# Token-major z, skip and gated row in the second phase, sums of squares on ScalarE, and a new order of seam loads and first gate products

### Which function is being tuned?

```
h = RMSNorm(x) @ w_in  ->  u | v | g | z (1024 each) | xBC (1536) | dt (16)
gMLP:  a = u * (W_s @ LayerNorm(v) + b) * silu(g)         per 128-token chunk, W_s block-lower-triangular
conv:  xs, B, C = silu(causal depthwise conv, width 4, of xBC)
SSD:   y = scan over chunks with decay exp(dt * A), state 128 x 64 per head, 16 heads
       y = y + xs * d_skip                                (the skip)
       b = RMSNorm(y * silu(z)) * norm_w                  (the gated row; the mean of squares is over 1024 channels of a token)
out = RMSNorm(x + [a | b] @ w_out)
```

### What was edited?

- Second phase: z is made with tokens on partitions (x as the stationary operand, the weights moving), in as many products as before for whole tiles. The skip goes into the PSUM bank of `inner` ahead of the intra-chunk products, with xs stationary and the diagonal matrix moving. VectorE adds the state part (`y_mid`) and, in a further operation on bf16 in SBUF, multiplies by silu(z). TensorE turns the finished row; VectorE copies the first half out of PSUM, ScalarE the second.
- `gram` and `diag` are gone; ScalarE squares the row and accumulates (1024 wide) in `rstd2`.
- First phase: in blocks after the first, `mix(0)` comes after the first projection block of step 1. In block 0, stores of hidden rows and loads of x are issued up to one step earlier.
- Seam: the second half of w_out is loaded by GpSimd's queue after the decayed x of tile 1; the second half-block of xBC (`sp_half(1)`) is loaded after the rows of tile 2.

```diff
for kk in range(8):
-                        ins = nc.tensor.matmul(R2[:, zb % 2 * 512:zb % 2 * 512 + 512], lhsT=Wz[:, kk, zb * 128:(zb + 1) * 128], rhs=xT[1][:, kk, :],
-                                               start=(kk == 0), stop=(kk == 7))
+                        ins = nc.tensor.matmul(R2[:, zb % 2 * 512:zb % 2 * 512 + 512], lhsT=xT[1][:, kk, zb // 2 * 128:zb // 2 * 128 + 128],
+                                               rhs=Wz[:, kk, zb % 2 * 512:zb % 2 * 512 + 512], start=(kk == 0), stop=(kk == 7))
                     z_full.inc(ins)
...
-                for h in range(8):
-                    block(Wx, CO[XS[h][0]], ld_wx[CO[XS[h][0]] // 2], x_full)
-                    if h == 1:
-                        pe_actot(m, wait_ring())
-                    if h == 3:
-                        pe_agT(m, wait_ring())
-                    block(Wg, h, ld_wg[h // 2], g_full)
-                    block(Wu, h, ld_wu[h // 2], u_full)
-
+                def mix(h):
                     pe.wait_ge(*xh_done(m))
...
                     mix_full.inc(ins)
+
+                for h in range(8):
+                    block(Wx, CO[XS[h][0]], ld_wx[CO[XS[h][0]] // 2], x_full)
+                    if m > 0 and h == 1:
+                        mix(0)
+                    if h == 1:
+                        pe_actot(m, wait_ring())
+                    if h == 3:
+                        pe_agT(m, wait_ring())
+                    block(Wg, h, ld_wg[h // 2], g_full)
+                    block(Wu, h, ld_wu[h // 2], u_full)
+
+                    if m == 0 or h > 0:
+                        mix(h)
                     if len(XS[h]) == 2:
...
                             act.wait_ge(mix_full, 64)
-                            silz_ready.inc(nc.scalar.activation(out=silz0[:, zb, :], in_=R2[:, zb % 2 * 512:zb % 2 * 512 + 512], func=AF.Silu))
+                            silz_ready.inc(nc.scalar.activation(out=xh1[:, zb // 2, zb % 2 * 512:zb % 2 * 512 + 512], in_=R2[:, zb % 2 * 512:zb % 2 * 512 + 512], func=AF.Silu))
             conv_out(106)
             conv_out(107)
...
                         x_kept(1)
-                    if 2 <= h < 6 and m + 2 < NB and h - 2 < ntil(m + 2):
+                    if 1 <= m and 2 <= h < 6 and m + 2 < NB and h - 2 < ntil(m + 2):
                         h_row(4 * (m + 2) + h - 2)
-                        if 1 <= m and m + 3 < NB and h - 2 < ntil(m + 3):
+                        if m + 3 < NB and h - 2 < ntil(m + 3):
                             x_in(4 * (m + 3) + h - 2)
-                    if m == 0 and h >= 5:
-                        for i in ([h - 5] if h < 7 else [2, 3]):
+                    if m == 0:
+                        if 1 <= h < 5:
+                            h_row(7 + h)
+                        for i in ([], [], [], [], [0], [1, 2], [3], [])[h]:
                             x_in(12 + i)
...
             st_a(8, 7)
-            sp_half(1)
...
         aT = [sb("aT%d" % i, (128, 8, 256), BF16) for i in range(2)]
-        silz = [b[:].rearrange("p i n -> p (i n)").rearrange("p (k t) -> p k t", t=512) for b in (xh1, HN)]
+        silz = [xh1[:], HN[:]]
         diagD = sb("diagD", (128, 8, 128), BF16)
...
         ye = [sb("ye%d" % i, (128, 512), F32) for i in range(2)]
-        yb = [sb("yb%d" % i, (128, 512), BF16) for i in range(2)]
+        yb = [sb("yb%d" % i, (128, D), BF16) for i in range(2)]
         bT = [sb("bT%d" % i, (128, 8, 128), BF16) for i in range(2)]
...
+        def z_of(t):
+            if t < 4:
+                return [(1, zb) for zb in ((2, 3), (4, 5), (6,), (7,))[t]]
+            return [(t // 4 + 1, 2 * (t % 4) + b) for b in range(2) if t < 30]
+
         def h_add(n, g):
...
             def z_block(m, zb, B, read, b):
-                T, (xb, n) = ntok(m), z_buffer(m)
+                xb, n = z_buffer(m)
                 pe.wait_ge(ld_xT[xb], n)
...
                 for k in range(8):
-                    ins = nc.tensor.matmul(B[b][:, 0:T], lhsT=Wz[:, k, zb * 128:(zb + 1) * 128], rhs=xT[xb][:, k, 0:T], start=(k == 0), stop=(k == 7))
+                    ins = nc.tensor.matmul(B[b], lhsT=xT[xb][:, k, zb // 2 * 128:zb // 2 * 128 + 128], rhs=Wz[:, k, zb % 2 * 512:zb % 2 * 512 + 512],
+                                           start=(k == 0), stop=(k == 7))
                 z_full.inc(ins)
...
                 pe.wait_ge(*read_Y[0])
+                pe.wait_ge(diag_set, g + 1)
+                for q in range(4):
+                    k = 4 * g + q
+                    nc.tensor.matmul(R2[:, q * 128:(q + 1) * 128], lhsT=xbc[f % 2][:, k, 128 * r:128 * r + 128], rhs=diagD[:, k, :], start=(q == 0),
+                                     stop=False, skip_group_check=True)
                 pe.wait_ge(M_ready, 2 * t + g + 1)
...
                     ins = nc.tensor.matmul(R2[:, q * 64:(q + 1) * 64], lhsT=Mt[t % 2][:, hd_ * 128:(hd_ + 1) * 128],
-                                           rhs=xtok[f % 2][:, r, hd_ * 64:(hd_ + 1) * 64], start=True, stop=True)
+                                           rhs=xtok[f % 2][:, r, hd_ * 64:(hd_ + 1) * 64], start=False, stop=(q == 7), skip_group_check=True)
                 yd_full.inc(ins)
...
             def turn(t, g):
...
-                f, r = t // 2, t % 2
-                tk = slice(128 * r, 128 * r + 128)
-                pe.wait_ge(diag_set, g + 1)
-                pe.wait_ge(ydd_ready, 2 * t + g + 1)
+                pe.wait_ge(row_ready, 2 * t + g + 1)
                 for q in range(4):
-                    k = 4 * g + q
-                    nc.tensor.matmul(R2[:, q * 128:(q + 1) * 128], lhsT=diagD[:, k, :], rhs=xbc[f % 2][:, k, tk], start=(q == 0), stop=False,
-                                     skip_group_check=True)
-                for q in range(4):
-                    ins = nc.tensor.matmul(R2[:, q * 128:(q + 1) * 128], lhsT=yb[g][:, q * 128:(q + 1) * 128], rhs=identB[:], start=False, stop=(q == 3),
-                                           skip_group_check=True)
+                    c = 512 * g + q * 128
+                    ins = nc.tensor.matmul(R2[:, q * 128:(q + 1) * 128], lhsT=yb[t % 2][:, c:c + 128], rhs=identB[:], start=True, stop=True)
                 yT_full.inc(ins)
-                read_Y[0] = (b_ready, 2 * t + g + 1)
+                read_Y[0] = (bA_ready, t + 1) if g == 0 else (bB_ready, t + 1)
...
             def state(t):
...
-            def gram(t, b):
-                pe.wait_ge(b_ready, 2 * t + 2)
-                pe.wait_ge(*read_Q[b])
-                for k in range(8):
-                    ins = nc.tensor.matmul(Q[b][:, 0:128], lhsT=bT[t % 2][:, k, :], rhs=bT[t % 2][:, k, :], start=(k == 0), stop=(k == 7))
-                gram_full.inc(ins)
-                read_Q[b] = (diag_ready, t + 1)
-
             def out_a(t, c):
...
             def out_b(t, c):
                 pe.wait_ge(ld_wo[1], 32)
+                pe.wait_ge(bA_ready, t + 1)
+                pe.wait_ge(bB_ready, t + 1)
                 pe.wait_ge(*read_O[c])
...
                     turn(t, 0)
-                if t < 32 and t != 3:
-                    m, zb = (1, 2 * t + 2) if t < 3 else (t // 4 + 1, 2 * (t % 4))
-                    z_block(m, zb, P, read_P, 0)
-                    z_block(m, zb + 1, P, read_P, 1)
+                for m, zb in z_of(t):
+                    z_block(m, zb, P, read_P, zb % 2)
                 if t < 34:
...
                     out_a(t - 1, 1)
-                    gram(t - 1, 1)
                 if t < 32:
...
         def act_scan():
             def silu_z(m, zb, B):
-                T = ntok(m)
                 act.wait_ge(z_full, 8 * m + zb + 1)
-                act.wait_ge(b_ready, max(0, 8 * (m - 1)))
-                silz_ready.inc(nc.scalar.activation(out=silz[m % 2][:, zb, 0:T], in_=B[:, (zb % 2) * 512:(zb % 2) * 512 + T], func=AF.Silu))
+                act.wait_ge(row_ready, max(0, 8 * (m - 1)))
+                silz_ready.inc(nc.scalar.activation(out=silz[m % 2][:, zb // 2, zb % 2 * 512:zb % 2 * 512 + 512],
+                                                    in_=B[:, (zb % 2) * 512:(zb % 2) * 512 + 512], func=AF.Silu))
...
             def lexp(t, g):
...
             def rstd2(t):
                 src, dst, ready = sg2[t % 2], rs2[t % 2], rs2_ready
-                act.wait_ge(diag_ready, t + 1)
+                act.wait_ge(row_ready, 2 * t + 2)
                 act.wait_ge(xb_ready, max(0, 2 * (t - 1)))
+                act.wait_ge(act_own, act_own.inc(nc.scalar.activation(out=junkB[:], in_=yb[t % 2][:], func=AF.Square, accum_out=src)))
                 act.wait_ge(act_own, act_own.inc(nc.scalar.activation(out=dst, in_=src, func=AF.Ln, scale=1.0 / 1024, bias=epsc)))
                 ready.inc(nc.scalar.activation(out=dst, in_=dst, func=AF.Exp, scale=-0.5))
+
+            def b_half1(t):
+                act.wait_ge(yT_full, 2 * t + 2)
+                act.wait_ge(b_full, max(0, 2 * (t - 1)))
```

(58 more changed lines are left out.)

### What does the profiler show before the change?

How to read it: one execution, slowest core, us unless ns; L and a number is a source line. 1 busy time by engine, 2 the same in 40 slices (tenths; PEclk the granted TensorE clock), 3 DMA queues, 4 the chain that set the end, 5 groups by cost and what they waited for, 6 DMA issues and landing times.

```text
span 1141.1 us, 22748 instructions; the slowest of 8 cores (1126.8 to 1141.1 us)
## 1 busy us (share of the span) xinstructions
PE 1077.9 (94%) x6744; PEld 556.0 (49%) x6744; DVE 938.6 (82%) x1382; ACT 678.2 (59%) x1200; POOL 372.2 (33%) x321
## 2 busy tenths in 40 slices
PE   5998899999999999999999679999999999999986
PEld 4443444444444444444456334555555555555553
DVE  3588888988888898968898648888888888889886
ACT  5675748475574846546565445666666666666642
POOL 4513424233242333424435322222222222222350
PEclk9999999999999999999999879999999999999999
DMA  7999873545454453534782875656566777666754
GB/s 222 247 159 185 218 209 106 175 135 139 159 141 159 124 168 111 150 97 106 181 190 95 211 214 133 205 145 199 161 183 153 201 182 200 161 168 176 176 186 130
DMA packets 215894, 190.03 MB, mean 167 GB/s; under 512 B 87745, under 2 KB 190189, under 8 KB 213566
## 3 DMA queue, kind: packets, MB, share of 16 engines
q1 hardware_dynamic: 198766, 171.80, 54.2%
q0 software_dynamic: 17008, 16.78, 9.5%
HBM read 114.78 MB, written 70.41 MB: 162 GB/s over the span
## 4 chain that ended last, share of the span: by engine, by line
PE 80%; DVE 6%; ACT 4%; issue 4%; DMA 3%; SPq 1%; DVEq 0%; ACTq 0%; POOL 0%; POOLq 0%
PE R L687 28%; PE MO L1602 10%; PE MO L1593 10%; PE R L1494 8%; PE R L648 5%; PE R L649 5%; DVE acc L1035 3%; PE R L1515 2%; DMA XF<-rd 1%; PE R L1526 1%; PE R L1549 1%; PE R L1536 1%; PE R L1552 1%; PE R L1583 1%; PE MO L721 1%
## 5 line engine op out<-in xcount | busy, mean ns | idle before, releaser
L1035 DVE SCALAR_TENSOR_TENSOR acc<-raw,cst,acc 128x512 f32<-128x512 bf16 (+1 forms) x324 | 300.0, 928 | 47.3 <-ACT raw L843 19.1
L1156 POOL TENSOR_TENSOR aTr<-mx,ug 128x512 bf16<-128x512 f32 (+1 forms) x72 | 90.0, 1249 | 336.6 <-DVE mx L1064 302.2
L687 PE MATMUL R<-xT,Wx 128*128 128x512 bf16 (+1 forms) x864 | 192.5, 368 | 4.8 <-ACT raw L843 3.1
L1865 POOL TENSOR_TENSOR hTf<-hTf,cdp 128x1024 f32<-128x1024 f32 x31 | 59.0, 1903 | 320.1 <-ACT hTb L1683 320.1
L835 ACT ACTIVATE acc<-R,cst 128x512 f32<-128x512 f32 (+1 forms) x108 | 81.2, 752 | 110.8 <-PE R L687 109.6
L687 PE MATMUL R<-xT,Wg 128*128 128x512 bf16 (+1 forms) x576 | 130.7, 370 | 4.9 <-DVE VagA L944 4.1
L1593 PE MATMUL MO<-Wo,aT 128*128 128x512 bf16 x544 | 131.5, 386 | 0.7 <-DVE XR L1781 0.7
L687 PE MATMUL R<-xT,Wu 128*128 128x512 bf16 (+1 forms) x576 | 129.2, 367 | 0.0
L1602 PE MATMUL MO<-Wo,bT 128*128 128x512 bf16 x544 | 126.8, 379 | 0.0
L687 PEld LDWEIGHTS R<-xT,Wx 128*128 128x128 bf16 x864 | 79.6, 98 | 81.4 <-issue 5.9
L1676 ACT ACTIVATE Mt<-R 128x512 bf16<-128x512 f32 x136 | 77.0, 596 | 61.1 <-PE R L1515 60.8
(11 more groups left out here) (249 smaller groups left out, 1913.7 us busy)
## 6 DMA issues: line engine op xcount, KB each, us to landing
XF<-xp SPq DMA_DIRECT2D x32, 512.0 KB, 5.1
XR<-xp SPq DMA_DIRECT2D x32, 512.0 KB, 4.6
yp<-XR SPq DMA_DIRECT2D x32, 512.0 KB, 5.3
actd<-actb SPq DMA_DIRECT2D x96, 128.0 KB, 2.5
aT<-atd SPq DMA_DIRECT2D x17, 512.0 KB, 5.9
atd<-aTr SPq DMA_DIRECT2D x64, 128.0 KB, 3.5
xtd<-xT SPq DMA_DIRECT2D x8, 1024.0 KB, 7.6
xT<-xtd SPq DMA_DIRECT2D x8, 1024.0 KB, 6.6
```

The costliest lines, as they stand in the source:

```text
L687: ins = nc.tensor.matmul(P[:, 0:T], lhsT=W[:, kk, c * 128:(c + 1) * 128], rhs=X[:, kk, 0:T], start=(kk == 0), stop=(kk == 7))
L1035: ins = nc.vector.scalar_tensor_tensor(out=A, in0=src, scalar=cwb[:, p, k:k + 1], in1=A, op0=ALU.mult, op1=ALU.add)
L1156: aT_ready.inc(nc.gpsimd.tensor_tensor(out=aTr[h % 4][:, 0:T], in0=mx[:, h % 2, 0:T], in1=ug[h % 2][:, 0:T], op=ALU.mult))
L1865: hdec_ready.inc(nc.gpsimd.tensor_tensor(out=H, in0=H, in1=cd, op=ALU.mult))
```

### How long did it take before?

| | |
|---|---|
| time, median of 3 runs | 1143.58 us (1143.54 to 1167.55) |
| profiled execution | 1142.43 us |
| span of its slowest core | 1141.1 us (the cores: 1126.8 to 1141.1) |
| busy share of the span | TensorE 94%, VectorE 82%, ScalarE 59%, GpSimd 33% |
| first phase, 120 to 640 us | TensorE busy 505.6 of 520.0 us, clock 0.99 |
| seam, 640 to 660 us | TensorE busy 10.5 of 20.0 us, clock 0.72, 298 GB/s |
| seam, 660 to 680 us | TensorE busy 16.6 of 20.0 us, clock 0.76, 169 GB/s |
| second phase, 800 to 900 us | TensorE 100.0, VectorE 88.3, ScalarE 64.3, GpSimd 26.3 of 100 us, clock 1.00 |
| second phase, 1000 to 1100 us | TensorE busy 97.7 of 100 us, clock 1.00 |

### Faster or slower?

The kernel now needs 2.2% more time.

The changed kernel takes 1170.77 us (median; 1164.87 to 1172.12) beside 1143.56 us before: 1.022 times the time, 95% interval 1.0194 to 1.0247, or 27 us more.

What follows compares the result with a forecast made beforehand. The prediction took TensorE to bound the kernel in both phases. It summed 1143.6 - 7 (second phase) - 7 (seam) - 4 (first phase) = 1125.6 us and forecast 1126 us, range 1110 to 1143.

Steps and rivals of the forecast that it cites:

- Seam: Between the phases: loads moved behind the decay rows of tile 2 return about 7 us of TensorE's 8.2 us wait.
- the chance that the moved half-block would be waited for: At the seam: the half-block of xBC moved behind may itself be waited for; no size given.
- Second phase: Removing the self-product saves 0.44 us a tile, of which 0.2 us is left: 7 us over 34 tiles.
- The self-product's 0.44 us: Second phase: the only TensorE work removed, holding the engine 0.44 us a tile, 15 us over 34 tiles.
- the wait at the second turn: Second phase: TensorE's turn of the row's second half waits about 0.1 us.
- First turn: Second phase: turning the first half waits for the silu(z) product, out 0.3 to 0.4 us after GpSimd; about 1 us earlier start.
- ScalarE's extra 1.9 us a tile: Second phase: ScalarE's added square and copy, near 1.9 us a tile, just fit.
- First phase: Gating products wait 6.3 us in six, mostly ahead of the first step; moving that one back returns perhaps 4 us.
- The rival named: Second phase: GpSimd collision and ScalarE's later release lock tiles to about 14.5 us, giving 1150 us; no chance of its own.

### Why was the prediction wrong?

The forecast was 1126 us, a gain, within 1110 to 1143; measured were 1170.8 us, a loss of 27 us.

The main cause is the meeting of two loads at the seam. The transposing load of xBC's second half-block was moved behind other loads, and the second half of w_out was moved to 3.9 us after its start. The load held its queue for 26.8 us and landed after 36.0 us, and TensorE waited 23.8 us for it (8.6 to 22.5 us on the other cores). With the second half of w_out held back until that load had landed, and nothing else changed, the load took 12.1 us on the queue, TensorE waited 0.8 us (at most 2.2 us on any core), and the kernel took 1150.1 us, 20.7 us less. The 6.5 us that are left over the kernel before are the second phase, about 12 us longer, less about 5 us that the seam then gained. The Trainium skill, "DMA: Bandwidth & Descriptors", Queues, rings and completion order, states that each DMA engine round-robins between the queues with work for it, packet by packet. The trace agrees in that both queues went on moving data to the end, 0.60 MB on the load's queue and 0.59 MB on w_out's from 664 to 680 us; no run here shows the single turns, and sharing by itself does not say why the two together moved so little.

Point by point:

- **Seam, forecast to give back 7 us.** This is the step that failed most. The forecast read the old wait of 8.2 us for the decay rows rightly, and it vanished. It named the chance that the moved half-block would be waited for, but gave it no price and did not ask what it would share the DMA engines with. It also took the two moves as one. With either one undone more than 10 us of the loss was gone: with w_out put back the kernel took 1155.0 us, with the half-block's load put back 1156.3 and 1160.1 us. Without the overlap the seam, from the last u block to the first product with w_out, was 5 us shorter than before the change (31.2 against 36.3 us on the slowest core; 4 us in the mean of the cores). So the gain from the old wait was judged about rightly, and the price of the new one was missing.
- **Second phase, forecast to give 7 us.** The sign was wrong. With only the second phase's arithmetic changed the kernel took 1153.1 us, 1.0101 times the time before. The self-product's 0.44 us was right: without the product with silu(z) a tile took 13.57 us instead of 14.00. The step that failed is the wait at the second turn, put at 0.1 us; it was 0.41 us. Both the self-product and the state products used to cover VectorE's chain on a half-row. The change took 0.44 us of cover away and made the chain longer by 0.59 us (0.17 us until the product starts and 0.42 us for it), to 2.15 us. TensorE's `out_a` and state products, from 903.32 us to 2.16 us later, no longer cover it, as the chain starts 0.27 us after them and a signal follows it. With 0.30 us at the first turn the waits are 0.71 us a tile, more than the 0.44 saved: 14.00 - 0.44 + 0.71 = 14.27 us, the measured tile. Over 34 tiles this is 9 us of the 12 that the second phase lost; the longest waits for the row, 1.0 to 2.5 us, stand in its first and last tiles, where the old kernel's were at most 1.1 us. Leaving out the product with silu(z) took 24.6 us away, or 0.72 us a tile over 34 tiles.
- **First turn, forecast to wait for a product slowed by GpSimd.** The forecast had the product with silu(z) come out 0.3 to 0.4 us after GpSimd's operation, with about 1 us given back because GpSimd starts earlier; of the 0.44 us its terms leave 0.44 - 0.2 - 0.1 = 0.14 us for this wait, and it was 0.30. Both parts came as told: the product ended 0.29 us after GpSimd's operation (913.10 and 912.81 us), and that operation began 0.07 us after the start of VectorE's chain, before the change 1.09 us after it. What the forecast had wrong is their weight. The product took 0.53 us beside GpSimd's operation and 0.42 us without it, so the collision is 0.11 us of the wait; the other 0.19 us, an estimate from these rows, comes from the longer chain. The Trainium skill, "SBUF — State Buffer", Terms, says that VectorE and GpSimd hold a shared port pair for a full instruction and that the loser blocks. By that rule the product would wait until 912.81 us and end 0.42 us later, at 913.23 us; the trace agrees to 0.13 us.
- **ScalarE's extra 1.9 us a tile, forecast to fit.** It did: with square and copy in place and only the product with silu(z) left out, the tile took 13.57 us.
- **First phase, forecast to give 4 us.** Moving the gating product of head 0 alone made no difference, 0.9996 times (0.998 to 1.0012). The six waits of up to 1.4 us became six of up to 0.8 us on the projection blocks for VectorE's gate product: part of the wait had only moved, and what was saved does not show in the time. Block 0's reordered stores and loads, which the forecast left out, go with a wait of 7.5 to 11 us for gate and u weights on the slowest core of all four kernels that have them, and with none on that of the four without; on other cores a wait of up to 3.9 us stands without them too. Their cost in time was not isolated. In the mean over the cores the first phase takes 559.4 to 562.8 us with them and 557.5 to 559.6 us without.
- **The rival named.** A tile of 14.5 us, and 1150 us for the kernel, was the forecast's strongest way to be wrong. The tile came out half way, at 14.27 us. That the kernel without the overlap of the two loads took just 1150.1 us is luck: the rival also counted on 11 us from seam and first phase, of which 4 to 5 us came. The largest term, the meeting of the two loads, was in neither sum.

### What carries over to other kernels?

When loads are moved, price them together, by what else holds the DMA engines during each: a transposing load that took 8 to 12 us on its queue took 27 when half of a bulk load on another queue was under way and the other half was issued behind it. Letting GpSimd wait for the landing before it issued that second half was enough to mend it. Work of the busiest engine can be cover: before a product is removed, add up what stands between a chain's start and the point that needs it, and compare it with the chain. Here 0.44 us were taken out of the cover and 0.59 us put into the chain, and the tile grew by 0.27 us.

### What did the runs show of the hardware?

- The transposing load of 10 blocks of 128 x 256 bf16 (655 KB) landed, on the slowest cores, 14.9 us after its issue in the kernel before and 20.9 us in the one with only the second phase changed, both with 4 MB of w_out issued 1.4 us behind its start; 14.1 us with 2 MB ahead and none behind; 19.7 us with 4 MB issued ahead; and 36.0 us with 2 MB ahead and 2 MB behind. So bulk behind it alone does not explain the 36 us, and neither does bulk ahead. The cores differ under the same order: in the changed kernel the load held its queue for 8.4 to 28.2 us. Over the 20 us of the worst stretch the DMA engines were full (share 1.39) and moved 93 GB/s, and a part of w_out landed only 30.8 us after its issue: both loads were slow. Why the two together hurt so much was not tried and stays open; shown is only that the time goes when the later 2 MB wait.
- A bf16 VectorE product of 512 columns within SBUF took 0.42 us, an f32 one from PSUM of the same size 0.69 us.
- When TensorE took up work at 680.36 us, behind a wait of 23.8 us, its granted clock was 0.50 (1.2 of 2.4 GHz). Until 684 us it stayed there, and the first w_out products started 0.43 us apart; from 685 us on it was 1.00.
